# The order of a hybrid decoder's small matmuls: by head instead of alternating between the array's halves

**Profiler page.** How to read it: one execution, slowest core, us unless ns; L and a number is a source line. 1 busy time by engine, 2 the same in 40 slices (tenths; PEclk the granted TensorE clock), 3 DMA queues, 4 the chain that set the end, 5 groups by cost and what they waited for, 6 DMA issues and landing times.

```text
span 1779.6 us, 26495 instructions
## 1 busy us (share of the span) xinstructions
PE 1714.3 (96%) x10147; PEld 1459.5 (82%) x10147; DVE 1409.0 (79%) x1714; ACT 939.0 (53%) x976; POOL 15.2 (1%) x32
## 2 busy tenths in 40 slices
PE   7998999999999999899999999999999999999996
PEld 6976889899998987688877888777887878787885
DVE  4878866576654887877578989898998989898995
ACT  4534323243333552432335777776767767776774
POOL 1000000000001000000000000000000000000000
PEclk9999999999999999999998999999999999999999
DMA  7523313355552442231545989898988989899970
GB/s 274 193 100 112 111 74 109 120 214 187 178 195 92 155 167 91 105 131 55 202 184 219 357 326 352 327 341 329 354 342 327 357 328 350 328 357 347 340 300 25
DMA packets 59597, 402.85 MB, mean 226 GB/s; under 512 B 8704, under 2 KB 9376, under 8 KB 11600
## 3 DMA queue, kind: packets, MB, share of 16 engines
q1 hardware_dynamic: 54432, 393.73, 59.2%
q0 software_dynamic: 1600, 3.97, 0.7%
q10 hardware_dynamic: 3440, 3.41, 0.5%
HBM read 396.60 MB, written 4.49 MB: 225 GB/s over the span
## 4 chain that ended last, share of the span: by engine, by line
PE 84%; DVE 11%; ACT 2%; issue 1%; DMA 1%; POOL 0%; DVEq 0%; ACTq 0%; SPq 0%; POOLq 0%
PE mA L2220 54%; PE mW L2220 28%; DVE slots_rounded L1552 1%; PE mA L2128 1%; DMA slots<-in_w_in_dram 1%; DVE SQ L1482 1%; DVE SCR L1397 1%; PE mW L2223 0%; DVE V L1984 0%; PE mW L2105 0%; DVE SCR L1711 0%; DVE SQ L1960 0%; DVE BIG L1780 0%; DVE SQ L1963 0%; ACT L926 0%
## 5 line engine op out<-in xcount | busy, mean ns | idle before, releaser
L1182 DVE TENSOR_TENSOR ring_low<-ring,WH 128x2048 fp32r<-128x2048 f32 x216 | 491.0, 2287 | 38.3 <-ACT WH L793 37.7
L793 ACT ACTIVATE WH<-ring 128x2048 fp32r<-128x2048 f32 x212 | 405.7, 1920 | 119.1 <-PE mA L2220 79.2
L2220 PE MATMUL mA<-XH,slots_rounded 128*128 128x264 f32 x1696 | 361.7, 289 | 2.8 <-DVE SCR L1464 2.8
L2220 PEld LDWEIGHTS mA<-XH,slots_rounded 128*128 128x128 f32 x1696 | 277.9, 189 | 9.0 <-issue 5.0
L2220 PE MATMUL mA<-WH,XEH 128*128 128x512 f32 x704 | 281.3, 400 | 2.4 <-issue 2.4
L2220 PE MATMUL mA<-WH,XEL 128*128 128x512 f32 x704 | 275.8, 392 | 0.0
L2220 PE MATMUL mA<-ring_low,XEH 128*128 128x512 f32 x584 | 230.2, 394 | 0.6 <-issue 0.6
L2220 PE MATMUL mA<-XL,slots_rounded 128*128 128x264 f32 x672 | 192.6, 287 | 0.0
L2220 PEld LDWEIGHTS mA<-WH,XEH 128*128 128x128 f32 x704 | 132.5, 188 | 35.2 <-issue 4.7
L2220 PEld LDWEIGHTS mA<-WH,XEL 128*128 128x128 f32 x704 | 132.6, 188 | 32.2
L1182 DVE TENSOR_TENSOR more_low<-more_ring,WH 128x2048 fp32r<-128x2048 f32 x48 | 109.8, 2288 | 31.9 <-ACT WH L793 31.8
(11 more groups left out here) (456 smaller groups left out, 3036.8 us busy)
## 6 DMA issues: line engine op xcount, KB each, us to landing
ring<-in_moe_dram SPq DMA_DIRECT2D x216, 1024.0 KB, 4.8
slots<-in_w_in_dram SPq DMA_DIRECT2D x58, 1024.0 KB, 4.8
more_ring<-in_moe_dram SPq DMA_DIRECT2D x48, 1024.0 KB, 4.9
slots<-in_ffn_up_dram SPq DMA_DIRECT2D x22, 1024.0 KB, 5.3
slots<-in_ffn_down_dram SPq DMA_DIRECT2D x12, 1024.0 KB, 4.8
slots<-in_w_branch_dram SPq DMA_DIRECT2D x8, 1024.0 KB, 4.7
slots<-in_w_out_dram SPq DMA_DIRECT2D x8, 1024.0 KB, 4.9
con<-in_const_dram SPq DMA_DIRECT2D x1, 1441.5 KB, 14.4
```

The costliest lines, as they stand in the source:

```text
L793: nact.activation(WH[:, HI_SLOT[j % PAIR], :], expert_slot(j), ACT.Copy).then_inc(weights_hi, 1)
L1182: v.tensor_tensor(expert_low(j), expert_slot(j), WH[:, HI_SLOT[j % PAIR], :].bitcast(F32), ALU.subtract)\
L2220: return nc.tensor.matmul(out, w, x, start=start, stop=stop, skip_group_check=True)
```

**Starting point.**

- median of three runs: 1781.61 us
- time of the profiled execution: 1781.61 us
- its span, first to last instruction: 1779.6 us
- mean granted TensorE clock: 0.984
- VectorE busy: 1409.0 us (79%)
- ScalarE busy: 939.0 us (53%)

**Task.**

```python
h = LN1(alpha*x + Mixer(x));  x = LN2(alpha*h + FFN(h))

u = x @ w_in + b_in              # columns for the branches and the gates
A = rwkv7(...)                   # 4 heads x 64, delta rule, state [value, key]
B = mlstm(...)                   # 4 heads x 64, s = (q k^T) * exp(mask), chunkwise
C = gla(...)                     # 4 heads, dk=32, dv=64
D = rglru(...)
merged = sum_g sigmoid(gates_g) * (branch_g @ w_branch[g])
out = merged @ w_out
```

**Change tried.** The matmuls of a head now stand together. In the mLSTM part the loop over the two heads of a tile, which was innermost, is now the outer one, and so each head's scores come right behind its own masks. In `rw.bk` the order of heads is 0, 2, 1, 3; in `rw.l` each head's matmul on 64 rows is followed by one on 128; in `rw.y` a head's eight record pairs come before the next head's. The waits of heads 2 and 3 in `ml.qk` are now for heads 0 and 1 one by one. Operands, outputs and the number of instructions are the same.

```diff
@@ ml.logd, ml.qk
-                for j in range(2):
-                    for b in range(2):
-                        h = 2 * j + b
-                        fill(f"ml.logd{h}")
...
-                    fill(f"ml.qk{2 * j}")
-                    if j:
-                        pe.wait_ge(*dve_of.at("ml.sd", l, 1))
-                    for at, s, t in ((0, slice(0, P), slice(0, TP)), (256, slice(P, TP), slice(P, TP))):
-                        for b in range(2):
-                            rows = slice(64 * b, 64 * b + 64)
-                            ins = mm(mW[:, 2 + b, at:at + t.stop - t.start], kk[rows, j, s], qq[rows, j, t])
...
+                for h in range(4):
+                    j, p0, b = h // 2, 64 * (h % 2), h % 2
+                    fill(f"ml.logd{h}")
...
+                    fill(f"ml.qk{h}")
+                    if h >= 2:
+                        pe.wait_ge(*dve_of.at("ml.sd", l, h - 2))
+                    mm(mW[:, 2 + b, 0:256], kk[p0:p0 + 64, j, 0:P], qq[p0:p0 + 64, j, 0:TP])
+                    mm(mW[:, 2 + b, 256:384], kk[p0:p0 + 64, j, P:TP], qq[p0:p0 + 64, j, P:TP])\
+                        .then_inc(*pe_of.step("ml.qk", h))
@@ ml.num (ml.c likewise)
-                for j in range(2):
+                for h in range(4):
+                    j, p0 = h // 2, 64 * (h % 2)
                     for b, lhs in ((j, None), (2 + j, C("ones", 64))):
                         for c in range(2):
-                            for e in range(2):
-                                h, p0 = 2 * j + e, 64 * e
...
@@ rw.bk
-                    for j in range(2):
-                        for first, w in ((0, BT), (2, KTL)):
-                            for e in range(2):
...
+                    for h in (0, 2, 1, 3):
+                        j, e, p0 = h // 2, h % 2, 64 * (h % 2)
+                        ar2 = AR[p0:p0 + 64, j, g, :, :].rearrange("p a t -> p (a t)")
+                        mm(mW[:, e, 256 * j:256 * j + 256], BT[p0:p0 + 64, j, tok], ar2)
+                        ins = mm(mW[:, 2 + e, 256 * j:256 * j + 256], KTL[p0:p0 + 64, j, tok], ar2)
@@ rw.l
-                    for j in range(2):
-                        for e in range(2):
-                            mm(mW[:, e, P * j:P * j + P], AR[64 * e:64 * e + 64, j, g, 0, :], BT[64 * e:64 * e + 64, j, tok])
                     for n in range(4):
                         e, j = divmod(n, 2)
                         h = 2 * j + e
+                        mm(mW[:, e, P * j:P * j + P], AR[64 * e:64 * e + 64, j, g, 0, :], BT[64 * e:64 * e + 64, j, tok])
                         ins = mm(mW[:, 2, 64 * h:64 * h + 64], MKS[:, n, 0:P], VTK[:, g, 64 * h:64 * h + 64])
@@ rw.y
-                    for j in range(2):
-                        for w, x in ((VTK, MKS), (ZZ, NB)):
-                            for e in range(2):
...
+                    for h in range(4):
+                        j, e = divmod(h, 2)
+                        n, p0 = 2 * e + j, 64 * e
+                        mm(mW[p0:p0 + 64, 2, P * j:P * j + P], VTK[:, g, 64 * h:64 * h + 64], MKS[:, n, P:2 * P], True, False)
+                        mm(mW[p0:p0 + 64, 2, P * j:P * j + P], ZZ[:, g, 64 * h:64 * h + 64], NB[:, n, P:2 * P], False, False)
                         for c in (0, 1):
-                            for e in range(2):
...
+                            ins = mm(mW[p0:p0 + 64, 2, P * j + 64 * c:P * j + 64 * c + 64], SS[p0:p0 + 64, j, 2 * g + c, :],
+                                     AR[p0:p0 + 64, j, g, 1, 64 * c:64 * c + 64], False, c == 1)
```

More of the change, by code:

```diff
@@ new lines, in _ @@
+                for h in range(4):
+                    j, p0, b = h // 2, 64 * (h % 2), h % 2
+                    fill(f"ml.logd{h}")
+                    if h >= 2:
+                        pe.wait_ge(*act_of.at("ml.d", l, h - 2))
+                    one = con[0:4, CC["ident"] + h:CC["ident"] + h + 1].broadcast_to([4, P])
+                    mm(mW[:, b, 0:256], one, MR[0:4, 3 * T:3 * T + TP], True, False)
+                    mm(mW[:, b, 0:128], C("ident"), C("neg"), False, True)
+                    mm(mW[:, b, 256:384], one, MR[0:4, 3 * T + P:3 * T + TP], True, False)
+                    mm(mW[:, b, 256:384], C("ident"), C("neg"), False, True).then_inc(*pe_of.step("ml.logd", h))
+                    fill(f"ml.qk{h}")
+                    if h >= 2:
+                        pe.wait_ge(*dve_of.at("ml.sd", l, h - 2))
+                    mm(mW[:, 2 + b, 0:256], kk[p0:p0 + 64, j, 0:P], qq[p0:p0 + 64, j, 0:TP])
+                    mm(mW[:, 2 + b, 256:384], kk[p0:p0 + 64, j, P:TP], qq[p0:p0 + 64, j, P:TP])\
+                        .then_inc(*pe_of.step("ml.qk", h))
@@ L2468, in _ @@
                 pe.wait_ge(*dve_of.at("ml.h", l))
[L2469 removed]
+                for h in range(4):
+                    j, p0 = h // 2, 64 * (h % 2)
                     for c in range(2):
[L2471 to L2474 removed]
+                        mm(mW[p0:p0 + 64, 0, P * j:P * j + 64], MKT[:, c, 64 * h:64 * h + 64], MVT[:, c, 64 * h:64 * h + 64],
+                           c == 0, c == 1)
                     for c in range(2):
[L2476 to L2479 removed]
+                        ins = mm(mW[p0:p0 + 64, 0, P * j + 64:P * j + 65], MKT[:, c, 64 * h:64 * h + 64], C("ones", 1),
+                                 c == 0, c == 1)
                 ins.then_inc(*pe_of.step("ml.c"))
```

16 lines of the change are left out of this document (2 added, 14 removed).

**Effect.** Change in run time: +1.5%.

| | before | after |
|---|---|---|
| median of four runs each | 1781.07 us | 1809.14 us |
| lowest to highest | 1780.44 to 1783.8 | 1805.95 to 1813.18 |
| time and span of the profiled execution | 1781.61, 1779.6 us | 1813.18, 1811.4 us |
| mean granted TensorE clock in it | 0.984 | 0.975 |

The changed kernel takes 1.0154 times as long, with a 95% interval of 1.0137 to 1.0172: 28 us, where 27 were forecast. The profiled execution is the slowest of its four.

A forecast was written before the change was run, and what follows sets the result against it. TensorE, busy 96% of the span, was taken to bound the kernel. 17.3 us at an unchanged clock, 5.6 for the clock in the block and 3.8 behind `rw.l` and `rw.y` gave 26.7: 1808 us, range 1795 to 1820.

The forecast's parts named there:

- `ml.qk`: Score matmuls, once per layer: a lone head's scores cost 0.85 us, as a pair did; +1.7 us per layer, 3.4 in all.
- `rw.l`: Twice per layer: 64-row and full-height matmuls alternate, nothing left to pair; 3.0 us instead of 1.56, +5.8 us in all.
- `rw.y`: Twice per layer: each head runs its records alone, 3.86 us instead of 1.93; +7.7 us in all.
- the rival of the column halves: In `rw.y`, a head's first matmuls run beside the last ones of the head before: 1799 us, 13%.
- rule of the drain: Cited for `rw.y`: a change of tiling mode drains TensorE, so the zero bound falls away and +7.7 us stays whole.
- `rw.bk`: TensorE still gets past four matmuls of one half; some 2.0 us as before, nothing added, with 1.37 us idle behind.
- `ml.num` and `ml.c`: TensorE still gets past four matmuls of one half; 0.1 us for the later start at each, 0.4 in all.
- strict order: TensorE passes two matmuls but not four, so `rw.bk`, `ml.num`, `ml.c` turn serial: 7.6 us more, 1816 us, 12%.
- The clock in the block: Masks and scores mostly at the low clock: blocks of 15.6 and 16.9 us, 5.6 us together beyond the added passes.
- The clock behind `rw.l` and `rw.y`: Two or three of these eight places bring the clock down, 1.5 us each: 3.8 us, bounds 0 and 12.
- rule of strict program order: Matmuls start and end strictly in program order, only weight loads pulled ahead; the prediction held that the trace disagrees.

The follow-up runs named there:

- the scores alone: Kernel before with only each head's scores moved right behind its own masks: 1789.92 us; run again for a second profile: 1791.49 us.
- the plain orders: Kernel before with only `rw.bk`, `ml.num` and `ml.c` in the new order, no other shape standing between the halves: 1787.35 us, ratio 1.0039.
- the block by shape: Kernel before with the matmuls of masks and scores, and of `gl.y`, grouped by shape; corrected version 1770.86 us, ratio 0.994.

**Why the prediction was right, and where it was not.**

The forecast was 17.3 us at an unchanged clock and 9.4 for the clock, 26.7 in all. The mean span grew by 26.7, and splits into 17.4 and 9.3 by the slope of the kernel before, into 20.2 and 6.5 by the changed kernel's own. Counted from the records at the full clock, the added work is 3.4 + 5.8 + 7.5 + 1.9 = 18.6 us. The total was met, and the largest terms for the reason that was given; that it was met to the tenth is luck, as the terms below, with their sizes as measured, add up to 2 or 3 us more (18.6 + 6.2 + 4.5). Of the steps one failed and several were off.

- *`ml.qk`*: 0.85 us for a lone head's scores, as said. 3.4 us forecast; the rest of the scores alone is 3.4 and 3.9. Right.
- *`rw.l`*: 1.56 to 3.00 us in three places and 3.20 where the clock fell inside it, forecast 3.0. Right. Alone it left 4.9 ± 1.1 where its records sum to 5.8.
- *`rw.y`*: +1.88 us each, forecast +1.93; VectorE's wait grew by the same. Right, and the rival of the column halves fell. Alone it left 8.8 where its records sum to 7.5. The Trainium skill's rule of the drain ("TensorEngine Tiling (Array Packing)", Key Properties), which the prediction cites, agrees with the trace: the step took twice as long, with no head's first matmuls beside the earlier ones of another.
- *`rw.bk`*: **this step failed.** "I take it that TensorE still gets past them" came from rows in which two matmuls were passed, and the limit is just there: 2.03 us two deep, 2.46 three deep, 2.89 four deep. The price was nothing all the same, since the idle time ahead of `rw.l` took it: 1.37 and 1.14 us shrank to 0.42 and 0.18. The cover that the prediction named held, the reason for 2.0 us did not.
- *`ml.num` and `ml.c`*: the same miss, without a cover. Forecast 0.4 in all. In the kernel that had only the plain orders they cost 1.13 + 0.81 + 2 × 0.16 = 2.3 us. The 1.13 was partly at the low clock; at the full one it is 0.81 + 0.16, 1.0 per layer and 1.9 in both. That lies between the 0.2 forecast per layer and the strict order's 3.3, since the second half starts with the fifth pass.
- *The clock in the block*: it fell there, as said, but the blocks took 16.57 and 19.58 us against 15.6 and 16.9 forecast. The figures it was held against were no firmer: 10.22 and 13.83 are one draw out of 9.2 to 14.4. Over all blocks seen the new order costs 17.2 − 12.4 = 4.8 us per layer, 9.6 in both; 3.4 of it passes, 6.2 the clock, forecast 5.6.
- *The clock behind `rw.l` and `rw.y`*: three of eight places, 4.5 us, forecast two or three and 3.8. All three were behind `rw.l`.
- *Strict order* (1816) would have passed by the total alone, being within 7 us. What told it apart was `rw.bk`: 2.89 us and not over 3.5, and two deep only 0.10 over alternating. The Trainium skill's rule of strict program order ("TensorE: Matmul & The Clock Gate", Part 3), which the prediction weighed, fails here as it did in the earlier trace rows.

What is open: why the same instructions run at the low clock in one execution and not in another; whether filling between the masks would hold a clock that is still up; and 2 us or so of the gain of the block by shape, where the records saved sum to about 6.0 us (2 × 2.1 from blocks that ran at the full clock, 2 × 0.88 from `gl.y`, 3.74 to 2.86) and the rest is 3.6.

**What to carry to other kernels.**

Matmuls on a half of the array should alternate between the halves, or at least stand no more than two float32 ones deep before the other half comes; and matmuls of different shape should be grouped by shape, not by head. One more trip to another shape and back cost 0.34 us here, and grouping was worth 11 to 13 us of 1781 when done in the other direction, of which the table lays 7 on the clock. And when a kernel's time moves by itself with the granted clock, split each run's difference by its clock before a small edit is blamed: one profile of a block that varies from 9.2 to 14.4 us proves nothing.

**What was not expected of the hardware.**

- TensorE takes in four passes of one half of the rows, and what stands behind more than these starts only when a place is free: 0.97 us late at 256 columns and four deep (with the fifth pass), 0.54 three deep (with the third), at once two deep.
- The clock can stay low under continuous work: 27.1 us at 0.50 with TensorE busy all the time, in a block of masks, scores and filling.
- A float32 kernel on one core varied by some 10 us from execution to execution (spans of 1775.3 to 1785.6 us), and all but a scatter of 1.1 us goes with the granted clock. How steeply differs between kernels: 1.73 us for each 0.001 before, 1.21 in the changed kernel.
- Eight matmuls per layer that nobody reads, put beside the lone scores, went with a kernel 4.1 us faster by the medians, not slower (1787.39 against 1791.49); the intervals touch.
